# Attention with exponentials and row maxima over 1024 columns instead of 512

**Trace summary.** The page is one execution under the profiler, slowest core; times in us unless marked ns, Lnnn a source line. Parts: engine busy times, 40 slices in busy tenths (PEclk is TensorE's granted clock), DMA queues, the critical chain, the costliest instruction groups (busy, mean ns, idle before and its releaser), DMA issues. The chain is left out here.

```text
span 3902.4 us, 58055 instructions
## 1 busy us (share of the span) xinstructions
PE 3433.8 (88%) x18780; PEld 2646.0 (68%) x18781; DVE 1800.3 (46%) x3340; ACT 1436.9 (37%) x3219; POOL 510.0 (13%) x597
## 2 busy tenths in 40 slices
PE   7996888499999979999999988991999999999980
PEld 5775777399999978888888864550566556565640
DVE  4555555444444438888888863433111111111116
ACT  4433454333333327777777761220011111111112
POOL 0110000244444420000000000003100000000003
PEclk9997999699999989999999998995999999999995
DMA  4224222311211221000000006330555797657728
GB/s 146 105 89 134 81 81 75 99 55 56 78 54 56 78 59 54 17 14 17 17 17 12 11 24 252 142 145 14 206 197 212 258 323 277 251 209 261 264 109 319
DMA packets 285860, 475.09 MB, mean 122 GB/s; under 512 B 65557, under 2 KB 137621, under 8 KB 284202
## 3 DMA queue, kind: packets, MB, share of 16 engines
q1 hardware_dynamic: 258234, 384.09, 28.4%
q0 software_dynamic: 20736, 65.07, 4.9%
q10 hardware_dynamic: 6768, 24.64, 2.0%
HBM read 358.39 MB, written 115.39 MB: 121 GB/s over the span
## 5 line engine op out<-in xcount | busy, mean ns | idle before, releaser
L1267 PE MATMUL scores<-kT,qT_tile 128*128 128x512 f32 x1024 | 357.2, 431 | 29.3 <-ACT probs L1426 27.9
L1357 DVE TENSOR_REDUCE row_max<-scores 128x1 f32<-128x512 f32 x512 | 350.2, 686 | 63.3 <-PE scores L1267 60.0
L1434 ACT ACTIVATE probs_T<-probs_turned 128x512 fp32r<-128x512 f32 x512 | 295.4, 613 | 167.5 <-PE probs_turned L1281 167.5
L1368 DVE TENSOR_TENSOR probs_T<-probs_turned,probs_T 128x512 fp32r<-128x512 f32 x512 | 341.9, 684 | 32.3 <-ACT probs_T L1434 25.2
L1292 PE MATMUL pv<-probs_T,v_parts 128*128 128x256 f32 x2080 | 353.1, 292 | 0.2
L1426 ACT ACTIVATE probs<-scores,minus_max 128x512 f32<-128x512 f32 x512 | 344.5, 693 | 5.5 <-DVE minus_max L1363 5.5
L2021 PE MATMUL gate_psum<-w_gate_slots,rows_T 128*128 x752 | 333.5, 596 | 9.8 <-DMA w_down_slots<-in_w_down 7.2
L2040 PE MATMUL down<-w_down_slots,hidden_T 128*128 x752 | 338.3, 592 | 0.0
L2027 PE MATMUL up_psum<-w_up_slots,rows_T 128*128 x1504 | 332.3, 379 | 0.0
L1281 PE MATMUL probs_turned<-ident_d,probs 128*128 128x128 f32 x2048 | 316.4, 277 | 11.4 <-DVE probs_T L1368 5.5
L2027 PEld LDWEIGHTS up_psum<-w_up_slots,rows_T 128*128 128x128 f32 x1504 | 285.8, 190 | 58.9 <-issue 22.5
(11 more groups left out here) (379 smaller groups left out, 5792.4 us busy)
## 6 DMA issues: line engine op xcount, KB each, us to landing
w_gate_slots<-in_w_gate SPq DMA_DIRECT2D x32, 2048.0 KB, 10.3
w_up_slots<-in_w_up SPq DMA_DIRECT2D x32, 2048.0 KB, 15.2
w_down_slots<-in_w_down SPq DMA_DIRECT2D x32, 2048.0 KB, 19.6
scratch_y<-y_block ACTq DMA_DIRECT2D x47, 512.0 KB, 4.0
scratch_tok<-features_by_token SPq DMA_DIRECT2D x12, 1024.0 KB, 5.1
scratch_feat<-features SPq DMA_DIRECT2D x12, 1024.0 KB, 4.5
scratch_y<-zeros_g SPq DMA_DIRECT2D x17, 512.0 KB, 5.4
x_in<-in_x SPq DMA_DIRECT2D x16, 512.0 KB, 3.9
```

The lines of the kernel that those rows point to most:

```text
L1267: ins = pe.matmul(sc[:, c, :], qT[:, j, h, :], kT[:, h // GROUP, part, c * 512:(c + 1) * 512], start=part == 0, stop=part == 1)
L1357: own.mark(dve.tensor_reduce(peak[:, h % 2, c:c + 1], sc[:, c, :], AX.X, ALU.max))
L1368: dve.tensor_tensor(part_of(h, 1, c), tr[:, c % TB, :, :], part_of(h, 0, c).bitcast(F32), ALU.subtract).then_inc(parts_ready.sem, 1)
L1434: act.activation(part_of(h, 0, c), tr[:, c % TB, :, :], ACT.Copy).then_inc(first_ready.sem, 1)
```

**Starting point.**

| what | value |
|---|---|
| median of 3 runs | 3904.23 us (3903.12 to 3906.21) |
| span of the profiled execution | 3902.4 us |
| attention at a steady pace, a stretch of 550 us (1600 to 2150 us) | TensorE busy 525.75 us, VectorE 478.90 us, ScalarE 421.51 us, granted clock 1.00 |
| row maxima of 512 columns in it | 330, so 82.5 heads, 6.67 us each |
| means in it | row maximum 686 ns, exponential 693 ns, rounding copy 613 ns, subtraction 684 ns |

**Reference program.**

```python
def bidir_gqa_blocks(q, k, v):
    scale = D ** -0.5
    def one_block(q_blk):                       # 128 queries
        s = jnp.einsum('bqkgd,bskd->bkgqs', q_blk, k).astype(jnp.float32) * scale
        p = jax.nn.softmax(s, axis=-1).astype(v.dtype)
        return jnp.einsum('bkgqs,bskd->bqkgd', p, v)
    o = lax.map(one_block, qb)
```

**Modification.** An exponential and a row maximum now cover two banks (1024 columns), so each head has two of each instead of four. The factor 1/8 is put into the keys when they are rounded, and the exponential no longer scales; the maximum is negated by the reduction that joins the halves, and a small multiplication goes. The scores of a bank wait for the exponential of its half. On VectorE the first subtraction now stands ahead of the maximum of the first half.

```diff
@@ -1181,7 +1181,7 @@
                     act.activation(by_head(v_parts[:, :, :, :])[:, :, 0:ATT_D], by_head(v_in[:, :, :, :]), ACT.Copy).then_inc(v_first, 1)
                     for g in range(K):
                         act.wait_ge(k_turned, g + 1)
-                        act.activation(banks(kT[:, g, 0, :]), turned_k[g][:, :, :], ACT.Copy).then_inc(k_first, 1)
+                        act.activation(banks(kT[:, g, 0, :]), turned_k[g][:, :, :], ACT.Copy, scale=SCALE).then_inc(k_first, 1)
 
                 @block.vector
                 def _(dve):
@@ -1193,13 +1193,16 @@
                     dve.tensor_tensor(v_both[:, :, ATT_D:], by_head(v_in[:, :, :, :]), v_both[:, :, 0:ATT_D].bitcast(F32), ALU.subtract)
                     for g in range(K):
                         dve.wait_ge(k_first, g + 1)
-                        dve.tensor_tensor(banks(kT[:, g, 1, :]), turned_k[g][:, :, :], banks(kT[:, g, 0, :].bitcast(F32)), ALU.subtract)
+                        dve.scalar_tensor_tensor(out=banks(kT[:, g, 1, :]), in0=turned_k[g][:, :, :], scalar=SCALE,
+                                                 in1=banks(kT[:, g, 0, :].bitcast(F32)), op0=ALU.mult, op1=ALU.subtract)
 
         TB = 2
-        peak = sb("row_max", [P, 2, C])
-        bias = sb("minus_max", [P, 2, 2])
+        HALVES = 2
+        CH = C // HALVES
+        peak = sb("row_max", [P, 2, HALVES])
+        bias = sb("minus_max", [P, 2])
         prob = sb("probs", [P, 2, SEQ])
-        row_sum = sb("row_sums", [P, 2, H, C])
+        row_sum = sb("row_sums", [P, 2, H, HALVES])
         over = sb("over_sum", [P, 2, 2])
         o_turned = sb("o_by_channel", [P, 2 * P])
         o_out = sb("o_tile", [P, 2, H * ATT_D])
@@ -1208,7 +1211,7 @@
         stored = Event(top, "d_stored", 16)
         ct = lambda n, per=1: Count(top, f"d_{n}", per)
 
-        scored, peak_ready, exped, turned = ct("scored", C), ct("peak_ready"), ct("exped", C), ct("turned", C)
+        scored, peak_ready, exped, turned = ct("scored", C), ct("peak_ready"), ct("exped", HALVES), ct("turned", C)
         first_ready, parts_ready = ct("first_ready", C), ct("parts_ready", C)
 
         q_turned, q_first, q_ready = ct("q_turned", 2), ct("q_first", 2), ct("q_ready", 2)
@@ -1276,7 +1279,7 @@
                 def turn(n, h, c):
 
                     pe.wait_ge(*(parts_ready.now(n, c - TB + 1) if c >= TB else parts_ready.last(n)))
-                    pe.wait_ge(*exped.now(n, c + 1))
+                    pe.wait_ge(*exped.now(n, c // CH + 1))
                     for q in range(4):
                         ins = pe.transpose(tr[:, c % TB, q, :], prob[:, h % 2, (4 * c + q) * P:(4 * c + q + 1) * P], ident[:, :])
                     ins.then_inc(turned.sem, 1)
@@ -1309,7 +1312,7 @@
 
                         p = pair(i, j, h)
                         some = lambda a, b: weigh((h // 2 - 1) % PAIRS, p - 1, h % 2, range(a, b))
-                        ahead = lambda c: score(n + 1, *nxt, c, n * C + c + 1) if nxt else None
+                        ahead = lambda c: score(n + 1, *nxt, c, n * HALVES + c // CH + 1) if nxt else None
                         ahead(0)
                         turn(n, h, 0)
                         ahead(1)
@@ -1350,17 +1353,16 @@
 
             @block.vector
             def _(dve):
-                own = Chain(dve, own_dve, 2 * (H * (C + 1) + PAIRS * 2))
-
-                def peak_of(n, h, c):
-                    dve.wait_ge(*scored.now(n, c + 1))
-                    own.mark(dve.tensor_reduce(peak[:, h % 2, c:c + 1], sc[:, c, :], AX.X, ALU.max))
+                own = Chain(dve, own_dve, 2 * (H * HALVES + PAIRS * 2))
+
+                def peak_of(n, h, half):
+                    dve.wait_ge(*scored.now(n, (half + 1) * CH))
+                    own.mark(dve.tensor_reduce(peak[:, h % 2, half:half + 1], sc[:, half * CH:(half + 1) * CH, :].rearrange("p c n -> p (c n)"), AX.X, ALU.max))
 
                 def minus_max(n, h):
                     b = h % 2
                     own.wait()
-                    own.link(dve.tensor_reduce(bias[:, b, 0:1], peak[:, b, :], AX.X, ALU.max))
-                    dve.tensor_scalar(bias[:, b, 1:2], bias[:, b, 0:1], -SCALE, None, ALU.mult).then_inc(peak_ready.sem, 1)
+                    dve.tensor_reduce(bias[:, b:b + 1], peak[:, b, :], AX.X, ALU.max, negate=True).then_inc(peak_ready.sem, 1)
 
                 def rest_of(n, h, c):
 
@@ -1389,15 +1391,12 @@
                         if h in (4, 6) and not last:
                             rest_of_queries(*following(i, j), h // 2 - 2)
 
+                        rest_of(n, h, 0)
                         if nxt:
                             peak_of(n + 1, nxt[0], 0)
-                            peak_of(n + 1, nxt[0], 1)
-                        rest_of(n, h, 0)
-                        if nxt:
-                            peak_of(n + 1, nxt[0], 2)
                         rest_of(n, h, 1)
                         if nxt:
-                            peak_of(n + 1, nxt[0], 3)
+                            peak_of(n + 1, nxt[0], 1)
                             minus_max(n + 1, nxt[0])
                         rest_of(n, h, 2)
                         rest_of(n, h, 3)
@@ -1410,8 +1409,8 @@
                 dve.wait_ge(blank_set, 1)
                 for b in range(2):
                     rest_of_queries(0, 0, b)
-                for c in range(C):
-                    peak_of(0, 0, c)
+                for half in range(HALVES):
+                    peak_of(0, 0, half)
                 minus_max(0, 0)
                 rounds(dve, own, tile)
                 for m in (PAIRS - 2, PAIRS - 1):
@@ -1419,12 +1418,12 @@
 
             @block.scalar
             def _(act):
-                def exp_of(n, h, j, c, free=None):
+                def exp_of(n, h, j, half, free=None):
                     act.wait_ge(*peak_ready.now(n))
                     if free is not None:
                         act.wait_ge(turned.sem, free)
-                    act.activation(prob[:, h % 2, c * 512:(c + 1) * 512], sc[:, c, :], ACT.Exp, bias=bias[:, h % 2, 1:2],
-                                   scale=SCALE, accum_out=row_sum[:, j, h, c:c + 1]).then_inc(exped.sem, 1)
+                    act.activation(prob[:, h % 2, half * CH * 512:(half + 1) * CH * 512], sc[:, half * CH:(half + 1) * CH, :].rearrange("p c n -> p (c n)"),
+                                   ACT.Exp, bias=bias[:, h % 2:h % 2 + 1], accum_out=row_sum[:, j, h, half:half + 1]).then_inc(exped.sem, 1)
 
                 def first_of(n, h, c, p):
 
@@ -1451,15 +1450,15 @@
                             if c == TB and h in (3, 5) and not last:
                                 first_of_queries(*following(i, j), (h - 3) // 2)
                             first_of(n, h, c, p)
-                        for c in range(C):
+                        for half in range(HALVES):
                             if nxt:
-                                exp_of(n + 1, *nxt, c, n * C)
+                                exp_of(n + 1, *nxt, half, n * C)
 
                 for b in range(2):
                     first_of_queries(0, 0, b)
                 act.wait_ge(blank_set, 1)
-                for c in range(C):
-                    exp_of(0, 0, 0, c)
+                for half in range(HALVES):
+                    exp_of(0, 0, 0, half)
                 rounds(act, None, tile)
                 for p in (TILES * PAIRS - 2, TILES * PAIRS - 1):
                     copy_output(p)
```

**Predicted.** The prediction took a loop per head through VectorE, ScalarE and TensorE as the bound. Gains of 0.5 and 0.2 us against 1.08 us gave about +0.35 us a head, +44 us over 127 rounds: 3946 us, range 3912 to 3970.

**Effect.** The edit cost 0.83% of the run time.

The changed kernel takes 3938.69 us (median; 3933.93 to 3941.39) against 3905.22 us of the kernel before in the same runs: ratio 1.0083, 95% interval 1.0069 to 1.0097, so 33.5 us slower. The profiled execution has a span of 3934.6 us.

The account below looks back on a forecast made before the run.

Parts of the forecast that it names:

- removed work on ScalarE and VectorE gains nothing unless the loop shortens: Attention rounds: one loop per head sets the length, TensorE idle only 24 us of 550, so removed work alone gains nothing.
- The later release of the scores: After the first exponential of a head begins: it releases the scores 1.25 us later instead of 0.83.
- The earlier first subtraction: VectorE's first subtraction starts about 3.2 us after the bias instead of 3.85, gaining 0.5 us a head in the mean.
- Two longer maxima between this subtraction and the next bias: VectorE: both longer maxima now lie between first subtraction and next bias, costing 2 x 0.54 = 1.08 us a head.
- The sum: All gains and costs of a round together: about +0.35 us a head, +44 us over 127 rounds.
- the last row maximum, and with it the bias, releases the exponentials: Start of each head's loop: the exponentials on ScalarE wait for VectorE's last row maximum; no separate size given.
- The dropped multiplication: VectorE, making the bias: the small multiplication that goes was to gain 0.2 us a head.
- Scaling the keys once: Rounding of the keys: putting the factor in happens once and costs nothing that shows.
- The way to the other side: Shorter exponentials bring rounding forward, TensorE's idle time goes, at most 37 us: about 3880 us; faster had chance 0.13.

**Why the prediction was nearly right, and where it was not.**

The measured outcome is 33.5 us more, 3938.69 against 3905.22 us; 3946 us were forecast, slower by 42 us.

The main cause: in the changed kernel a round closes over VectorE. The first subtraction now stands ahead of every row maximum in VectorE's list, so no maximum is taken while VectorE waits for that subtraction's rounding copy; the subtraction, both wide maxima, the second subtraction and the joining reduction follow one another without a gap, and the next exponential begins 0.04 us behind the bias. That loop is 1.26 us from an exponential to the first score, 1.84 to the first subtraction and 3.77 to the next exponential, 6.87 us in all; the 127 rounds took 6.664 us in the mean before and 6.923 us after. With wide exponentials kept, and maxima of 512 columns in the order of before, the time was 3926.5 us; with the same maxima in the changed order it was 3953.5 us, so the order alone cost 27 us there. Wide maxima in the order of before were not run, so what the order alone costs in the changed kernel is not shown; there the evidence is the gapless list.

Behind it stands a second cause, which cost 20 us when it was the only one. The wide exponential frees the first score bank 1.25 us after it begins and no longer after 0.83, and the next scores, transposes and rounding copies hang on it. Wide exponentials alone cost 20 us: 3926.5 us against 3906.4 us for the kernel before with only the keys scaled and the bias negated by the reduction. When just the first of them was split in two again, that kernel took 3885.7 us, some 21 us less than the kernel before. So merging the last two exponentials of a head gained 21 us, and merging the first two cost 41. The same split in the changed kernel as it stands gave nothing (3952.6 us, 14 us more), since there VectorE's list sets the pace and ScalarE, with three exponentials first, begins the first rounding copy 3.11 us after the first exponential instead of 2.46. So the two are not independent shares: going from the kernel with only the keys scaled and the bias negated over wide exponentials (+20 us) and the new order (+27) to wide maxima (-15) gives +32 us, but wide maxima in the new order under narrow exponentials cost 74 us (3980.0 us), and the wide exponentials then give 41 of it back.

Point by point:

- That removed work on ScalarE and VectorE gains nothing unless the loop shortens: right. In 550 us of attention VectorE's busy time fell from 478.90 to 426.63 us and ScalarE's from 421.51 to 388.25, with TensorE at 494.12 instead of 525.75, in a slower kernel.
- The later release of the scores, forecast at 1.25 us: 1.26 us measured.
- The earlier first subtraction, forecast at 3.2 us after the bias: 3.14 us measured, and 3.85 or 3.58 us before, in turn. The gain is 0.71 and 0.44 us, in the mean 0.58 and not 0.5. This is one term that was sized too small.
- Two longer maxima between this subtraction and the next bias, forecast at 1.08 us: from start to start of the next instruction they take 1.13 and 1.24 us where single ones took 0.60 and 0.72, so 1.05 us.
- The sum, forecast at +0.35 us a round (its own terms, 1.08 - 0.5 - 0.2, make 0.38): with the measured terms it is 1.05 - 0.58 - 0.19 = 0.28 us, against 0.26 measured in the mean, so the forecast was 0.09 us, or 11 us over the rounds, too high. About half of that is no term of the sum: leaving out the six long rounds of the kernel before (7.47 to 7.79 us), which the forecast did not see, the rounds became 0.30 us longer, 38 us in all, and the changed kernel, which has no such round, saves 5.4 us there.
- That the last row maximum, and with it the bias, releases the exponentials was not so in the kernel before. There the first exponential waited for the last rounding copy on ScalarE. The dropped multiplication, counted as a gain of 0.2 us, gave nothing when it was the only change beside the scaled keys (3906.4 us, 1.0002 times the kernel before). It is a fair term of VectorE's loop in the changed kernel, but as a gain against before it was unfounded. The sum stands even so, as the wait for the rounding copy was inside the 3.85 us from the bias to the first subtraction that the forecast took as its starting point.
- Scaling the keys once costs nothing that shows: right, by the same run.
- The way to the other side, in which rounds get shorter until TensorE's own work stops them at about 3880 us, did not happen with this change. The kernel with maxima of 512 columns in the order of before, and of the wide exponentials only the first split, came near that time with 3885.7 us, but not by that way: its rounds got shorter, yet TensorE was idle for 23.8 us of 550, about as long as in the kernel before (24.3).

**What to carry to other kernels.**

When two instructions are merged, ask who waits for the first one's result, not only what the pair costs: here two exponentials of 693 ns became one of 1112 ns, a gain in busy time, and the scores behind the first came 0.42 us later in every round. Merge the instructions late in a chain and leave the first one, which releases another engine, short, where that release is what the round waits for. In an engine's fixed list, work that is ready belongs into the wait for work that is not; here moving it behind the wait cost 27 us, and the wider maxima gave back only 15.

**What was not expected of the hardware.**

A next bank's score does not start at the end of an exponential's own row: it started 1.26 us after a 1112 ns exponential began and 0.82 us after one of 690 ns, in both cases just after the row of about 0.2 us that reads out the row sum. An exponential with a row sum thus releases its reader some 0.14 us later than its row says. A copy without a row sum did so sooner: in the kernel before, TensorE loaded weights 0.05 us after the row of the output copy ended (1806.18 to 1806.23).

A wide exponential gave the better time on the second half and the worse on the first. A mixed set (512, 512, 1024) beat four of 512 by 20.7 us and two of 1024 by 40.8 us, with the maxima as before.
